# First group on the feed-forward's PSUM banks with VectorE reordered, and a piece's last tiles written straight to the stage

### What does this kernel compute?

```python
def mixer_block(h, hist_b, hist_c, spatial_fn, ...):
    z = h @ w_in
    za_u, za_v, zb_a, zb_g, zc_b, zc_c, zc_x = jnp.split(z, list(s), axis=-1)
    u = jax.nn.gelu(za_u)
    v = layernorm(jax.nn.gelu(za_v), a_ln_g, a_ln_b)
    ya = u * spatial_fn(v, ws_tril, a_bias)               # "mix": 8 heads, chunks of 128
    glu = zb_a * jax.nn.sigmoid(zb_g)
    xb = jnp.concatenate([hist_b, glu], axis=1)
    yb = causal_dwconv(xb, b_conv_w) + b_conv_b           # 31 taps
    yb = jax.nn.silu(layernorm(yb, b_ln_g, b_ln_b))       # "conv rows"
    cx = zc_c * zc_x
    xc = jnp.concatenate([hist_c, cx], axis=1)
    yc = zc_b * causal_dwconv(xc, c_conv_w)               # 3 taps
    y = jnp.concatenate([ya, yb, yc], axis=-1) @ w_out
    return (y, ...)

for l in range(DEPTH):
    x = x + mixer_block(rmsnorm(x, norm1_g[l]), ...)
    h = rmsnorm(x, norm2_g[l])
    x = x + jnp.square(jax.nn.relu(h @ w_ff1[l])) @ w_ff2[l]
y = rmsnorm(x, norm_f_g)
```

### Which lines change?

ScalarE's second-norm copy of a piece's last group writes `h2T` itself, and the DMA copy `copy_h2` with its waits is gone; for pieces after the first, ScalarE first waits until the piece before has read the stage (`p_f1`), and where first-layer units of that piece stand at "N2" the copy comes behind them. For group 0 alone, the mix goes to banks 2 and 3 instead of 5 and 6, the conv rows to bank 0, their transposed normalised rows to bank 1, and the output projection to banks 0 to 3 instead of 4 to 7; the waits of group 1's projections and of the first units follow. VectorE's program for group 0 is written out in a new order. In every group, ScalarE does one Silu of a single column before it waits for the conv rows.

```diff
@@ -173,12 +173,17 @@
-    c = 0
-    for i in range(k + 1):
-        ng = len(groups1(i))
-        if ng > j:
-            c += (1 if early_tiles(i, j)[1] > 0 else 0) + (1 if j == ng - 1 else 0)
-    return c
+    return sum(1 for i in range(k + 1) if len(groups1(i)) > j and early_tiles(i, j)[1] > 0)
+def straight(m):
+    return ending(m) is not None
+def f1_late(m):
+    return any(u[0] < ending(m) and u[2] == 1 for u in units_at(m + 1, "N2"))
...
@@ -369,6 +375,20 @@
+        def bank_sp(m, i):
+            return (2 if m == 0 else 5) + i
+        def bank_c1(m):
+            return 0 if m == 0 else 7
+        def bank_c2(m):
+            return 1 if m == 0 else 4
+        def bank_wo(m, i):
+            return i if m == 0 else 4 + i
...
@@ -483,12 +503,8 @@
-            k = ending(m)
-            if k is None:
+            if kept(m) > 0:
                 eng.wait_ge(S.hds, 16 * kept(m))
-            else:
-                j = len(groups1(k)) - 1
-                eng.wait_ge(S.h2l[j], 16 * h2_loads(k, j))
...
@@ -547,16 +563,6 @@
-            def copy_h2(k):
-
-                m = last_group(k)
-                t0, n = tile0(m) - FT0[k], nt(m)
-                if k > 0:
-                    sp.wait_ge(S.p_f1, b1(k))
-                sp.wait_ge(S.a_nv, NC(qn2(m) + 1))
-                sp.dma_start(out=h2T[:, t0:t0 + n, :, :].rearrange("p t c n -> p t (c n)"),
-                             in_=h2s[:, 0:n, :, :].rearrange("p t c n -> p t (c n)")).then_inc(S.h2l[len(groups1(k)) - 1], 16)
-
...
@@ -712,7 +716,10 @@
                 pe.wait_ge(S.a_nv, NC(qn1(m) + 1))
-                if m > 0:
+                if m == 1:
+                    pe.wait_ge(S.a_gv, 2)
+                if m > 1:
                     pe.wait_ge(S.d_ya, 2 * m - 1)
...
@@ -720,7 +727,10 @@
                 pe.wait_ge(S.win[1], 32 * (ly(m) + 1))
-                if m > 0:
+                if m == 1:
+                    pe.wait_ge(S.a_u, 1)
+                if m > 1:
                     pe.wait_ge(S.d_ya, 2 * m)
...
@@ -728,7 +738,11 @@
                 pe.wait_ge(S.win[2], 32 * (ly(m) + 1))
-                if m > 0:
+                if m == 1:
+                    pe.wait_ge(S.a_nv, NC(qn1(1) + 1))
+                    pe.wait_ge(S.a_hl, 2)
+                if m > 1:
                     pe.wait_ge(S.d_wo, 2 * TI(m))
...
@@ -781,7 +795,10 @@
-                    if i == 0:
+                    if m == 0:
+                        pe.wait_ge(S.d_bd, 4)
+                    elif i == 0:
                         pe.wait_ge(S.a_gv, TI(m + 1))
...
@@ -850,26 +870,32 @@
                 pe.wait_ge(S.d_tap, 62 * (m + 1))
-                if m + 1 < NM:
+                if m == 0:
+                    pe.wait_ge(S.d_bb, 8)
+                elif m + 1 < NM:
                     pe.wait_ge(S.a_nv, NC(qn1(m + 1) + 1))
...
                     for c in range(2):
-                        ins = pe.transpose(ps[7][:, tt * 256 + c * 128:tt * 256 + (c + 1) * 128], acc[:, c, tt * 128:(tt + 1) * 128], ident[:])
+                        ins = pe.transpose(ps[bank_c1(m)][:, tt * 256 + c * 128:tt * 256 + (c + 1) * 128], acc[:, c, tt * 128:(tt + 1) * 128], ident[:])
                     ins.then_inc(S.p_ct, 1)
...
                 pe.wait_ge(S.d_yt, TI(m + 1))
-                if hl_of(m) is not None:
+                if m == 0:
+                    pe.wait_ge(S.a_sel, 4)
+                elif hl_of(m) is not None:
                     pe.wait_ge(S.a_hl, 2 * (hl_count(m) + 1))
...
                     for tt in range(nt(m)):
-                        ins = pe.transpose(ps[4][:, c * n + tt * 128:c * n + (tt + 1) * 128], yt[:, tt, c * 128:(c + 1) * 128], ident[:])
+                        ins = pe.transpose(ps[bank_c2(m)][:, c * n + tt * 128:c * n + (tt + 1) * 128], yt[:, tt, c * 128:(c + 1) * 128], ident[:])
                     ins.then_inc(S.p_yb, 1)
...
@@ -880,12 +906,12 @@
                     for half in range(2):
-                        if tt == 0 and half == 1 and m + 1 < NM:
+                        if tt == 0 and half == 1 and 0 < m < NM - 1:
                             pe.wait_ge(S.a_th, m + 2)
-                        if tt == 1 and half == 0 and m + 1 < NM:
+                        if tt == 1 and half == 0 and 0 < m < NM - 1:
                             pe.wait_ge(S.d_g, m + 2)
                         for k in range(8):
-                            ins = pe.matmul(ps[4 + 2 * tt + half][:], lhsT=cat[:, k, tt * 128:(tt + 1) * 128],
+                            ins = pe.matmul(ps[bank_wo(m, 2 * tt + half)][:], lhsT=cat[:, k, tt * 128:(tt + 1) * 128],
                                             rhs=Wout[:, k, half * 512:(half + 1) * 512], start=(k == 0), stop=(k == 7))
...
@@ -945,12 +971,15 @@
                 if b == 0 and uh == 0 and hc == 0:
-                    pe.wait_ge(S.h2l[j], 16 * h2_loads(k, j))
+                    if h2_loads(k, j) > 0:
+                        pe.wait_ge(S.h2l[j], 16 * h2_loads(k, j))
+                    if j == len(groups1(k)) - 1:
+                        pe.wait_ge(S.a_nv, NC(qn2(last_group(k)) + 1))
                 if u >= 2:
...
                 else:
-                    pe.wait_ge(S.a_sel, 4)
-                    pe.wait_ge(S.d_bb, 8)
+                    pe.wait_ge(S.d_wo, 4)
                 n = 128 * n_t
...
@@ -966,7 +995,7 @@
                 else:
-                    pe.wait_ge(S.d_bd, 4)
+                    pe.wait_ge(S.d_wo, 4)
                 for c in range(8):
...
@@ -1071,11 +1100,17 @@
-                act.wait_ge(S.p_sp, 2 * (m + 1))
-                act.wait_ge(S.d_ya, 2 * (m + 1))
+                k = ending(m)
+                if k is None:
+                    act.wait_ge(S.p_sp, 2 * (m + 1))
+                    act.wait_ge(S.d_ya, 2 * (m + 1))
+                elif k > 0:
+                    act.wait_ge(S.p_f1, b1(k))
                 for tt in range(nt(m)):
                     act.wait_ge(S.p_nt, NC(qn2(m)) + tt + 1)
-                    act.activation(out=h2s[:, tt, :, :], in_=psb[6 + tt].rearrange("p (c n) -> p c n", c=8), func=AF.Copy
+                    dst = h2s[:, tt, :, :] if k is None else h2T[:, tile0(m) - FT0[k] + tt, :, :]
+                    act.activation(out=dst, in_=psb[6 + tt].rearrange("p (c n) -> p c n", c=8), func=AF.Copy
                                    ).then_inc(S.a_nv, 1)
...
@@ -1130,9 +1165,10 @@
                     act.wait_ge(S.sto, 16 * NSS)
+                act.activation(out=tab[:], in_=mhalf[:, 0:1], func=AF.Silu)
                 act.wait_ge(S.p_yb, 2 * m + 2)
                 for c in range(2):
-                    act.activation(out=cat[:, 4 + c, :n], in_=ps[4][:, c * n:(c + 1) * n], func=AF.Silu, scale=blg(ly(m), c),
+                    act.activation(out=cat[:, 4 + c, :n], in_=ps[bank_c2(m)][:, c * n:(c + 1) * n], func=AF.Silu, scale=blg(ly(m), c),
                                    bias=blb(ly(m), c)).then_inc(S.a_yb, 1)
...
@@ -1225,9 +1261,12 @@
                 units(units_at(m, "A4"))
-                if m > 0:
+                late = m > 0 and straight(m - 1) and f1_late(m - 1)
+                if m > 0 and not late:
                     n2v(m - 1)
                 units(units_at(m, "N2"))
+                if late:
+                    n2v(m - 1)
                 av(m, 0)
...
@@ -1516,6 +1555,34 @@
+            def first_group():
+                some_taps(0, 9)
+                setup(0)
+                some_taps(0, 8)
+                cx(0)
+                some_taps(0, 12)
+                setup(1)
+                some_taps(0, 3)
+                vstat(0, 0)
+                vstat(0, 1)
+                for k in range(3):
+                    convc(0, k)
+                vnorm(0)
+                some_taps(0, 6)
+                yc(0)
+                some_taps(0, 4)
+                norm_x(1, qn1(1), 0)
+                some_taps(0, 62)
+                ya(0, 0)
+                ystat(0)
+                ya(0, 1)
+                ynorm(0)
+                glu(1)
+                some_taps(1, 12)
+                wo(0)
+                some_taps(1, 6)
...
@@ -1525,16 +1592,12 @@
             for m in range(NM):
-                units(units_at(m, "A3"), m, 9)
                 if m == 0:
-                    setup(0)
-                    some_taps(m, 8)
-                else:
-                    norm_x(m - 1, qn2(m - 1), 1)
+                    first_group()
+                    continue
+                units(units_at(m, "A3"), m, 3)
+                norm_x(m - 1, qn2(m - 1), 1)
                 cx(m)
-                if m == 0:
-                    some_taps(m, 12)
-                    setup(1)
                 units(units_at(m, "A4"), m, 9)
...
```

More of the change, by code:

```diff
@@ L315, in build_nc @@
         mhalf = sb("mhalf", [128, 2], F32)
+        tab = sb("tab", [128, 1], F32)
         nst = sb("nst", [128, 2, 3, 2], F32)
@@ L646, in second_norm @@
             def second_norm(m):
-                if ending(m) is None:
+                if not straight(m):
```

(12 more changed lines are left out.)

### What does the profiler show before the change?

The page is one execution under the profiler, slowest core; times in us unless marked ns, Lnnn a source line. Parts: engine busy times, 40 slices in busy tenths (PEclk is TensorE's granted clock), DMA queues, the critical chain, the costliest instruction groups (busy, mean ns, idle before and its releaser), DMA issues.

```text
span 1571.0 us, 29696 instructions; the slowest of 8 cores (1553.7 to 1571.0 us)
## 1 busy us (share of the span) xinstructions
PE 1444.7 (92%) x9434; PEld 880.0 (56%) x9434; DVE 980.3 (62%) x2124; ACT 629.2 (40%) x1298; POOL 287.4 (18%) x432
## 2 busy tenths in 40 slices
PE   4659869999999999897999999999998999999997
PEld 3436546567665655555656565656555555545554
DVE  2885668778775755665687666777666674643213
ACT  2224415345343524434335334435345244344333
POOL 5202212111111121310121111111112111112111
PEclk9789999999999999998999999999999999999999
DMA  9998969956788668999656688555576766569992
GB/s 168 183 188 107 181 105 229 185 96 141 108 223 167 121 99 170 160 217 219 142 83 135 96 215 171 127 82 118 83 167 188 134 106 92 106 125 241 138 125 77
DMA packets 169913, 228.57 MB, mean 145 GB/s; under 512 B 7230, under 2 KB 141602, under 8 KB 169762
## 3 DMA queue, kind: packets, MB, share of 16 engines
q0 software_dynamic: 135232, 131.09, 58.3%
q1 hardware_dynamic: 34530, 95.58, 18.5%
HBM read 310.72 MB, written 43.84 MB: 226 GB/s over the span
## 4 chain that ended last, share of the span: by engine, by line
PE 77%; issue 7%; DVE 6%; DMA 6%; ACT 3%; POOL 1%; DVEq 0%; ACTq 0%; POOLq 0%; SPq 0%
PE ps L971 26%; PE ps L956 25%; PE ps L707 11%; PE ps L888 8%; DMA W<-w_ff 3%; PE ps L751 3%; DVE acc L1294 2%; PE ps L803 2%; DVE xn L1307 1%; DMA Win<-w_in 1%; DMA hd<-uv 1%; ACT L1135 1%; PE ps L872 1%; DMA h2T<-uv 1%; DVE XF L1495 0%
## 5 line engine op out<-in xcount | busy, mean ns | idle before, releaser
L956 PE MATMUL ps<-h2T,W 128*128 128x384 bf16 (+1 forms) x3328 | 511.0, 309 | 24.5 <-ACT rlt L1182 12.4
L971 PE MATMUL ps<-W,aT 128*128 128x512 bf16 x2176 | 492.9, 381 | 3.4 <-DVE XF L1495 2.2
L956 PEld LDWEIGHTS ps<-h2T,W 128*128 128x128 bf16 x3328 | 323.8, 99 | 181.2 <-issue 37.3
L1294 DVE SCALAR_TENSOR_TENSOR acc<-G,cA,acc 128x256 f32<-128x256 f32 x960 | 401.8, 478 | 0.4
L1495 DVE TENSOR_TENSOR XF<-ps,XF 128x512 f32<-128x512 f32 x272 | 187.6, 690 | 285.9 <-PE ps L971 285.3
L971 PEld LDWEIGHTS ps<-W,aT 128*128 128x128 bf16 x2176 | 211.7, 98 | 243.4 <-issue 10.5
L1182 ACT ACTIVATE rlt<-ps 128x384 bf16<-128x384 f32 (+1 forms) x416 | 186.8, 450 | 368.8 <-PE ps L956 368.1
L1611 POOL DMA_DIRECT2D W<-w_ff x224 | 172.4, 773 | 787.5 <-PE ps L971 421.5
L707 PE MATMUL ps<-hT,Win 128*128 128x256 bf16 (+1 forms) x2016 | 235.5, 272 | 12.4 <-DMA Win<-w_in 7.1
L707 PEld LDWEIGHTS ps<-hT,Win 128*128 128x128 bf16 x2016 | 191.7, 100 | 54.5 <-issue 17.3
L1197 ACT ACTIVATE aT<-rlt 128x384 bf16<-128x384 bf16 (+1 forms) x416 | 194.9, 475 | 0.0
(11 more groups left out here) (119 smaller groups left out, 715.6 us busy)
## 6 DMA issues: line engine op xcount, KB each, us to landing
W<-w_ff POOLq DMA_DIRECT2D x224, 512.0 KB, 8.9
XF<-xm SPq DMA_DIRECT2D x34, 512.0 KB, 11.3
xm<-XM SPq DMA_DIRECT2D x16, 1024.0 KB, 4.4
xf<-XF SPq DMA_DIRECT2D x17, 512.0 KB, 8.8
y<-XF SPq DMA_DIRECT2D x17, 512.0 KB, 4.2
XM<-xin SPq DMA_DIRECT2D x8, 1024.0 KB, 9.2
XM<-xf SPq DMA_DIRECT2D x8, 1024.0 KB, 8.8
hd<-uv SPq DMA_DIRECT2D x11, 512.0 KB, 8.6
```

Of the source, the lines that this page charges most:

```text
L956: ins = pe.matmul(ps[u % 2][:, 0:n], lhsT=W[uh][:, c, hc % 4 * 128:(hc % 4 + 1) * 128], rhs=h2T[:, t0:t0 + n_t, c, :], start=(c == 0), sto ...
L971: ins = pe.matmul(ps[2 + u % 2][:], lhsT=aT[:, c, t * 128:(t + 1) * 128], rhs=W[2 + half][:, c, :], start=(c == 0), stop=(c == 7))
L1294: ins = dve.scalar_tensor_tensor(out=dst, in0=src, scalar=bcw(l, k, c), in1=dst, op0=ALU.mult, op1=ALU.add)
```

### What were the times without the change?

| | before |
|---|---|
| time, median of three runs | 1570.14 us |
| profiled execution, its own time | 1572.64 us |
| its span (slowest core) | 1571.0 us |
| spans of the eight cores | 1553.7 to 1571.0 us |
| TensorE busy | 1444.7 us (92%) |
| VectorE busy | 980.3 us (62%) |
| ScalarE busy | 629.2 us (40%) |
| TensorE busy in 0 to 120 us, by 20 us | 4.47, 15.38, 17.34, 9.23, 12.98, 11.28 us |
| mean granted TensorE clock there | 1.00, 0.83, 0.91, 0.66, 0.83, 0.83 |
| DMA share there | 0.86, 1.18, 1.10, 1.03, 1.15, 0.63 |

### What was expected?

TensorE was taken to bound the kernel once feed-forward pieces run, with group 0 a serial relay before. From 1570 us: minus 13 at the first feed-forward matmul, plus 3 taken back, minus 4 later, gives 1556 us, range 1546 to 1566.

### What happened to the run time?

Change in run time: -0.76%.

The changed kernel takes 1559.53 us (median of four runs, 1557.65 to 1561.59) against 1570.43 us (median of four runs): the ratio of the two kernels is 0.9924, with a 95% interval of 0.9901 to 0.9946. On the 1570.4 us of before that is 11.9 us less (8.5 to 15.5). Some executions on this chip run slower, with a lower clock on one die; every ratio here is estimated from the others, and it is not that of the two medians, which are 10.9 us apart. The profiled execution's slowest core spans 1557.9 us (1571.0 before), the eight cores 1540.9 to 1557.9 us.

The account below looks back on a forecast made before the run.

Parts of the forecast that it names:

- 13 us were forecast: At the first feed-forward matmul: the sum of 6.5 us at the output projection, about 3 from taps and 3.9 from the copy.
- The relay of group 0: Group 0, VectorE to TensorE: v about 9 us sooner, output projection near 80 us instead of 86.70, 6.5 us sooner.
- The 9 filter taps instead of 18: VectorE behind group 0's output projection, before the second norm: 9 taps instead of 18, about 3 us saved.
- every microsecond saved here would move the rest forward: Group 0's serial relay before the feed-forward pieces: every microsecond saved there should move the rest forward.
- The copy, forecast as worth 3.9 us: Store-stage DMA copy of 7.90 us before the first feed-forward matmul; v projection ran meanwhile, so removal saves about 3.9 us.
- Three us given back to saturated transfers: Until about 104 us transfers are saturated, first-block weights still arrive, next stores meet weight loads: 3 us of lead lost.
- Four us at the later pieces: Later pieces: ScalarE waited 18.8 us for two copies, TensorE 12.4 us for rectified tiles; 4 us credited.
- The slower end that was feared: Lead wholly lost, ScalarE's in-order waits stall TensorE about 2 us at six piece ends, copies' overlap lost: about 1582 us; slower 0.05.

### Why the forecast held, and where its terms were off

The forecast was 1556 us, 14 us less, within 1546 to 1566. The kernel takes 1559.5 us and is 11.9 us faster (8.5 to 15.5). The total held, but in part by luck: its terms erred in opposite directions. At the first feed-forward matmul 13 us were forecast and 17.0 came, 3 were taken back and 8.6 went, and of the 4 credited to later pieces some 2.4 came, for another reason than the one given.

*The main cause.* The feed-forward's first matmul no longer waits for a DMA copy that the sync engine issued behind other work. With the whole change it starts at 99.5 us (median of the cores), before at 116.5. With that copy put back at all piece ends, and everything else of the change kept, it starts at 116.1 us, the second group's output is stored at 161.8 us (161.1 before, 152.7 with the change), and the kernel is only 3.0 us faster than before instead of 11.9. With the direct write alone and nothing else it is 6.8 us faster. What cost the time was the copy's place and not the copying: put back, but for the first piece issued ahead of the fetches that wait for a store to land, the copy does no harm, and the kernel is 14.3 us faster than before.

*The relay of group 0* (the mixer's first group, in which VectorE, ScalarE and TensorE wait for each other in turn), *forecast 6.5 us sooner at the output projection.* The projection starts at 79.1 us instead of 86.7 on the slowest cores, the output is stored 6.7 us sooner (89.3 us against 96.0, medians), and the normalisation of v, with which VectorE's part of it begins, comes at 55.6 us instead of 65.0. The 9 filter taps instead of 18 that follow, forecast at 3 us, take 3.64 us instead of 7.21. This was right, and the early output needs both VectorE's new order and the new PSUM banks: with the order put back it comes at 93.7 us, with the banks put back at 94.8. But the forecast that every microsecond saved here would move the rest forward was not: with either of the two put back the time stays within 2.5 us of the whole change, and the intervals do not part them.

*The copy, forecast as worth 3.9 us.* This was the term that was mis-sized. The 3.9 us were TensorE's wait on one core, the slowest; on the eight cores it was 3.9 to 7.0 us. More than that, it was priced where it stood before. Once group 0 is earlier, the copy does not become earlier with it: the sync engine works through its program in order, stood until the store had landed (91.6 to 101.7 us with the copy put back), and TensorE's wait grew to 12.9 to 18.5 us. So the copy would have eaten the whole lead that the forecast had summed ahead of it. The price in the final kernel is some 9 us at the second group's output (161.8 against 152.7 us).

*Three us given back to saturated transfers.* The mechanism is there, but it is not the whole, and the size was not right: of 17.0 us at the first feed-forward matmul 8.4 are left at the second group's output, so 8.6 were given back. Between these two points TensorE stood idle for 11.0 us (4.6 before; medians of the eight cores) and was busy for 42.3 us (40.6 before). Two new waits stand there. The third group's x reuses the buffer of group 0's rows, is fetched only when their store has landed, and landed behind weights and input tiles; ScalarE, which takes its squares ahead of rectifying the units' results, waited for it 5.7 to 9.9 us on all eight cores, and before on none. With that x fetched ahead of 1 MB of other input this wait is 0.8 to 5.1 us and the second group's output comes 1.8 to 2.8 us sooner, little above the spread between traces (up to 1.6 us). The other wait has nothing to do with transfers: TensorE waits 3.2 to 4.5 us on all eight cores, and before on none, until VectorE has normalised the second group's v. VectorE is there only 9.3 us sooner than before (112.1 us against 121.4), so TensorE's lead of 17 us ran past VectorE's own. How the 8.6 us divide between the two waits was not measured. The clock follows them: on the slowest core, where TensorE worked for 1.3 of the 8 us from 112 to 120 us, the granted clock fell to 0.50 (1.2 GHz, the lower of its two levels) from 116 to 124 us, while before it was 1.00 from 116 to 148 us; that goes with the 1.7 us more of busy time.

The store of group 0's rows took 10.6 us where the median of such stores is 4.7, while the weights were still streaming. That agrees with what the Trainium skill says in "DMA: Bandwidth & Descriptors", section "Issuing engines are not separate DMA queues": transfers issued by different engines run on the same 16 DMA engines and interleave. The DMA share there was 1.14 for 80 to 100 us. It was no new cost: the same store took 9.5 us before.

*Four us at the later pieces, because ScalarE's waits for the copies go away.* Here the reason fell. Past 175 us TensorE waits 8.3 us for ScalarE's rectified tiles before (median of the eight cores), and just as long with the direct write alone, although that kernel has none of ScalarE's waits for copies (9.8 to 22.5 us before). With the whole change it is 5.9 us, and with all copies put back into the change 5.8 us. So some 2.4 us are won there, and not by the direct write. With VectorE's order put back, or the banks, it stays at 5.9 us too; and these two act only in the first two groups. What is left is ScalarE's early table load in all groups, which is the likely cause; it was not run by itself. The outputs say the same: between those of the fourth and the sixth group the kernels with the early load win 1.8 to 2.5 us on the kernel before, even with all copies back, and the direct write alone 0.6 us. The load took 1.28 us in both kernels, which agrees with the 1283 ns of the Trainium skill, "ScalarE activation tables: per-element evaluation and per-set limits", section "What a function is on this engine".

*The slower end that was feared*, ScalarE held up in order at the later pieces by its wait for the last matmuls of the piece before, is not seen: past 175 us TensorE's waits for rectified tiles fell from 8.3 to 5.9 us.

What stays open: around the change of layers (between the outputs of groups 7 and 9) the differences against before, as medians of the eight cores, move by 0.6 to 6.2 us in the profiled executions of these kernels, in both directions and with no part of the change to go by; so a lead is read here up to group 7, and the sum from the times. And the 1.6 us between the whole change and the kernel that fetches the third x first are not resolved by its times.

### What carries over to other kernels?

Price a transfer by when its issuing program can reach it, not by its length or by the wait seen today: a copy behind a wait for another transfer's landing stays where it is when its producer gets faster, and the lead made ahead of it is lost. Before a relay is shortened, list everything that its consumer needs next (here the copy, then the third group's x and VectorE's v) and ask which transfer hangs on the same store and how far the other engines' programs lead; here 7.7 us of lead at the first matmul beyond them were worth nothing. And to tell a transfer's cost from its place, move it in the program before removing it.

### What was not expected of the hardware?

A copy of 512 KB from SBUF to SBUF, which touches no HBM, took 7.9 us in the kernel before, 11.6 us behind 2 MB of fetches and 8.2 us ahead of them; ScalarE wrote the same rows in two instructions of 1.02 us, straight from PSUM, where they replace two copies that it made anyway.
